# First five projection tiles of a decoder step fed with raw tokens: gain moved to their weights, token factor to their accumulators

### Which function is being tuned?

```python
def _layer(x, p_l, conv_buf, h0, attend, lw):
    ...
    h = _rmsnorm(x, norm_mix)          # x * rsqrt(mean(x*x) + eps) * norm_mix
    z = h @ w_in
    xr, gr, q, k, v, iq, ik, iw, ga, gb = jnp.split(z, _split_points(), axis=-1)
    ...
    x = x + (jax.nn.sigmoid(ga) * branch_a + jax.nn.sigmoid(gb) * branch_b) @ w_o
    ...
```

### Which lines change?

Raw tokens are turned, once, into `x` and into a rounded pair `r_hi`, `r_lo`; the five tiles of iq and ik multiply these. Their weight tiles are multiplied by the gain (a column per partition, `gainT`) before they are rounded: tile 0 in two halves, and 2, 3 and 4, by GpSimd, and tile 1 by VectorE. The sum of squares is taken over features, from `x`: ScalarE squares, VectorE adds chunks, and one product with ones puts each token's sum on all partitions. The token factor `rb` scales the five accumulators as VectorE reads them out. Meanwhile the normalized rows for the later units are made from `x` by VectorE (`normal_rows`, `normal_lo`) and ScalarE (`normal_hi`). GpSimd makes the second half of each tile of `x` as `r_hi + r_lo`. The second turning (jobs "x" and "xs") is gone. Cut to its core, removed functions left out where they stand in the section above:

```diff
     def w_in(kind, j, cols=P):
-        return (kind, j, [("w_in", 0, DC, W_AT[kind] + P * j, cols, "h", 0)])
+        operand = "r" if kind in ("iq", "ik") else "h"
+        return (kind, j, [("w_in", 0, DC, W_AT[kind] + P * j, cols, operand, 0)])
...
     jobs = [("h", TT, 0), ("h", TT, 1)] + [("h", t, k) for t in range(TT) for k in range(2)]
-    jobs += [("x", t, k) for t in range(TT) for k in range(2)] + ["xs", "prm"]
+    jobs += ["prm"]
...
-    xtok = place("xtok", [P, TT + 1, D], F32, "act_hi")
-    lines = place("lines", [NH, LW], F32, "act_hi", 22656)
+    xtok = place("xtok", [P, TT + 1, D], F32, "h_hi")
+    r_hi = place("r_hi", [P, DC, T], F32R, "qT")
+    r_lo = place("r_lo", [P, DC, T], F32R, "act_hi", 8704)
+    gain8 = place("gain8", [DC, P], F32, "tail")
+    gainT = place("gainT", [P, DC])
+    lines = place("lines", [NH, LW], F32, "vtok")
...
-    junk = place("junk", [P, D], F32, "iqT")
-    xn = place("xn", [P, TT + 1, D], F32, "qT")
...
                 if n >= len(UNITS):
                     return
-                _, _, (_, _, rc, _, cc, _, _) = UNITS[n]
-                act.wait_ge(w_loaded[n % RING], 16 * (n // RING + 1 + it))
+                _, _, (_, _, rc, _, cc, operand, _) = UNITS[n]
+                if operand != "r":
+                    act.wait_ge(w_loaded[n % RING], 16 * (n // RING + 1 + it))
+                elif n == 1:
+                    act.wait_ge(w_gain_v, 1)
+                else:
+                    act.wait_ge(w_gain_p, n + 1)
                 if n >= RING:
                     act.wait_ge(w_used, n - RING + 1 + 4 * it)
                 sc.copy(whi[:, n % RING, 0:rc, 0:cc], wraw[:, n % RING, 0:rc, 0:cc]).then_inc(w_hi, 1)
...
             def root(dst, src, signal):
                 sc.activation(dst, src, ACT.Sqrt).then_inc(signal, 1)
...
+            def raw_hi(t, k):
+                job = ("h", t, k)
+                got_job(act, job)
+                if k == 0:
+                    dst, src = turned(job, x)
+                    sc.copy(dst, src).then_inc(x_ok_a, 1)
+                dst, src = turned(job, r_hi)
+                sc.copy(dst, src).then_inc(h0_hi, 1)
+            def first_weights(k):
+                act.wait_ge(w_gain_p, k + 1)
+                chunks = slice(DC // 2 * k, DC // 2 * (k + 1))
+                sc.copy(whi[:, 0, chunks, :], wraw[:, 0, chunks, :]).then_inc(w_hi if k else w0_hi, 1)
+            def start_square(c):
+                if c == 0:
+                    act.wait_ge(x_ok_a, TT + 1)
+                elif c == DC // 2:
+                    act.wait_ge(x_ok_p, TT + 1)
+                if c >= 2:
+                    act.wait_ge(s_add, c - 1)
+                sc.activation(sqt[c % 2][:], x[:, c, :], ACT.Square).then_inc(s_sq, 1)
+            def start_root():
+                act.wait_ge(s_mean, 1)
+                root(rb[:], rb[:], s_root)
+                act.wait_ge(s_root, 1)
+                sc.copy(held[:, :, 0:HT], two(rb[:])).then_inc(s_root, 1)
+            def normal_hi(c):
+                act.wait_ge(hn_ok, c + 1)
+                sc.copy(h_hi[:, c, :], hmul[c % 2][:]).then_inc(hn_hi, 1)
             act.wait_ge(pool_const, 1)
             sc.activation(stat[:, 32:33], stat[:, 33:34], ACT.Sqrt)
...
+            for t in (TT, 0, 1, 2):
+                raw_hi(t, 0)
+                raw_hi(t, 1)
+            raw_hi(TT - 1, 0)
+            first_weights(0)
+            raw_hi(TT - 1, 1)
+            first_weights(1)
+            for c in range(DC // 2):
+                start_square(c)
             round_weights(1)
+            for c in range(DC // 2, DC):
+                start_square(c)
             round_weights(2)
...
+            start_root()
             round_weights(3)
             def decay_start():
             n = 0
             for t in tiles_of("iq"):
-                got_tile(act, t)
-                read_tile(sc.copy(two(iqT[:, t, :]), acc(t)), t)
+                if t < 2:
+                    for c in range(DC // 2 * t, DC // 2 * (t + 1)):
+                        normal_hi(c)
                 round_weights(n + RING)
                 n += 1
                 if n == 2:
                         dst = iks[:, 2 * k:2 * k + 2, :].rearrange("p b s -> p (b s)")
                         read_job(sc.copy(dst, bank(("iks", k))), ("iks", k))
             t = tiles_of("ik")[0]
-            got_tile(act, t)
-            link(sc.copy(two(ikw[0:HD + NH, :]), acc(t)[0:HD + NH]))
-            sc.copy(two(ik2[0:HD, :]), acc(t)[0:HD])
-            read_tile(sc.copy(two(ik2[HD:P, :]), acc(t)[0:HD]), t)
+            act.wait_ge(ik_ok, 1)
+            sc.copy(ik2[0:HD, :], ikw[0:HD, :])
+            read_tile(sc.copy(ik2[HD:P, :], ikw[0:HD, :]), t)
             round_weights(n + RING)
             n += 1
...
             v.memset(ones[:], 1.0).then_inc(ones_ok, 1)
...
+            dve.wait_ge(gain_col, 1)
+            v.tensor_copy(gainT[:], held[:, 0, 0:DC]).then_inc(gain_ok, 1)
+            halves = [("h", t, k) for t in start_order for k in range(2)]
+            def raw_lo(t, k):
+                job = ("h", t, k)
+                dve.wait_ge(h0_hi, halves.index(job) + 1)
+                dst, src = turned(job, r_lo)
+                hi, _ = turned(job, r_hi)
+                read_job(v.tensor_tensor(dst, src, hi.bitcast(F32), ALU.subtract), job)
+            def start_add(c):
+                dve.wait_ge(s_sq, c + 1)
+                if c == 0:
+                    ins = v.tensor_copy(sqacc[:], sqt[0][:])
+                else:
+                    dve.wait_ge(s_add, c)
+                    ins = v.tensor_tensor(sqacc[:], sqacc[:], sqt[c % 2][:], ALU.add)
+                ins.then_inc(s_add, 1)
+            def scaled_queries(j):
+                t = NTH[("iq", j, False)]
+                got_tile(dve, t)
+                read_tile(v.tensor_tensor(two(iqT[:, j, :]), two(rb[:]), acc(t), ALU.mult), t)
+            def normal_rows(c):
+                if c >= 2:
+                    dve.wait_ge(hn_hi, c - 1)
+                    dve.wait_ge(hn_lo, c - 1)
+                v.scalar_tensor_tensor(two(hmul[c % 2][:]), two(x[:, c, :]), gainT[:, c:c + 1], held[:, :, 0:HT],
+                                       ALU.mult, ALU.mult).then_inc(hn_ok, 1)
+            def normal_lo(c):
+                dve.wait_ge(hn_hi, c + 1)
+                v.tensor_tensor(h_lo[:, c, :], hmul[c % 2][:], h_hi[:, c, :].bitcast(F32), ALU.subtract)\
+                    .then_inc(hn_lo, 1)
+            for t in start_order:
+                raw_lo(t, 0)
+                raw_lo(t, 1)
+            dve.wait_ge(w_loaded[1], 16)
+            dve.wait_ge(gain_ok, 1)
+            v.tensor_tensor(wraw[:, 1, :, :], wraw[:, 1, :, :], gain_rows(P), ALU.mult).then_inc(w_gain_v, 1)
+            for c in range(DC):
+                start_add(c)
+            dve.wait_ge(s_sum, 1)
+            link(v.tensor_scalar(two(rb[:]), held[:, :, 0:HT], 1.0 / D, EPS, ALU.mult, ALU.add))
+            v.reciprocal(rb[:], rb[:]).then_inc(s_mean, 1)
+            dve.wait_ge(s_root, 1)
+            scaled_queries(0)
+            dve.wait_ge(s_root, 2)
+            for c in range(DC):
+                normal_rows(c)
+                if c >= 1:
+                    normal_lo(c - 1)
+                if c == DC // 2 - 1:
+                    scaled_queries(1)
+            normal_lo(DC - 1)
+            scaled_queries(2)
+            scaled_queries(3)
             for k in (1, 3):
                 got_job(dve, ("iks", k))
...
                         ins.then_inc(xc_ok, 1)
+            kw = HD + NH
+            t = FIRST_TILE["ik"]
+            got_tile(dve, t)
+            v.tensor_tensor(two(ikw[0:kw, :]), two(rb[0:kw, :]), acc(t)[0:kw], ALU.mult).then_inc(ik_ok, 1)
             got_job(dve, "ik")
-            kw = HD + NH
             src = bank("ik")[:, 0:(TT + 1) * kw].rearrange("p (t c) -> p t c", c=kw)
             link(v.tensor_copy(iktok[:, 0:TT, :], src[:, 0:TT, :]))
             read_job(v.tensor_copy(iktok[0:NS, TT, :], src[0:NS, TT, :]), "ik")
                 ins.then_inc(pool_step, 1)
                 pool.wait_ge(pool_step, steps[0])
+            def gained_weights(n, k=None):
+                cc = UNITS[n][2][4]
+                pool.wait_ge(w_loaded[n % RING], 16 * (n // RING + 1))
+                chunks = slice(0, DC) if k is None else slice(DC // 2 * k, DC // 2 * (k + 1))
+                w = wraw[:, n % RING, chunks, 0:cc]
+                g_.tensor_tensor(w, w, gain_rows(cc)[:, chunks, :], ALU.mult).then_inc(w_gain_p, 1)
+            def first_lower(k):
+                if k == 0:
+                    pool.wait_ge(w0_hi, 1)
+                elif k == 2:
+                    pool.wait_ge(w_hi, 1)
+                g_.tensor_tensor(wlo[:, 0, 2 * k:2 * k + 2, :], wraw[:, 0, 2 * k:2 * k + 2, :],
+                                 whi[:, 0, 2 * k:2 * k + 2, :].bitcast(F32), ALU.subtract)\
+                    .then_inc(w_lo if k == 3 else w_first, 1)
+            def raw_sum(t):
```

(102 more changed lines are left out.)

### Where does the old version spend its time?

One profiled execution on the slowest core, in us unless ns is written; L12 is line 12 of the kernel. 1 busy time (PEld: TensorE's weight loads), 2 busy tenths in 40 slices (PEclk: granted clock), 3 DMA queues, 4 the chain that ended last, 5 costly groups with the idle time before them and its releaser, 6 DMA issues.

```text
span 1030.5 us, 19288 instructions
## 1 busy us (share of the span) xinstructions
PE 1005.6 (98%) x7845; PEld 960.3 (93%) x7845; DVE 498.5 (48%) x780; ACT 421.1 (41%) x715; POOL 443.8 (43%) x301
## 2 busy tenths in 40 slices
PE   6999999999999999999999999999999999999997
PEld 4986998789999899899999999999999999999997
DVE  5126899588995335423554343333001333334475
ACT  5324233688985343333334322232122223233545
POOL 2423441176787445434532543333444333334440
PEclk9999999999999999999999999999999999999999
DMA  6633365542231344033262422322233232132502
GB/s 189 199 53 82 99 188 174 157 143 63 82 102 39 93 103 103 22 97 91 62 188 84 138 87 83 100 62 77 80 111 102 85 100 66 52 89 60 151 15 88
DMA packets 168751, 101.98 MB, mean 99 GB/s; under 512 B 12626, under 2 KB 160754, under 8 KB 168418
## 3 DMA queue, kind: packets, MB, share of 16 engines
q1 hardware_dynamic: 168674, 100.91, 34.6%
HBM read 93.26 MB, written 7.63 MB: 98 GB/s over the span
## 4 chain that ended last, share of the span: by engine, by line
PE 92%; DVE 2%; DMA 2%; ACT 2%; issue 1%; SPq 0%; POOL 0%; DVEq 0%; ACTq 0%; POOLq 0%
PE psD L1942 81%; PE psX L1890 2%; PE psX L2137 1%; PE psX L2206 1%; PE held L2230 1%; PE held L1890 1%; PE psD L2334 1%; PE psX L2024 1%; DMA x<-x_saved 1%; DMA wraw<-in_w_in 0%; DVE xn L1179 0%; DMA xtok<-in_x_prompt 0%; PE held L2094 0%; PE held L2151 0%; DMA ptok<-in_p_sample 0%
## 5 line engine op out<-in xcount | busy, mean ns | idle before, releaser
L1734 POOL TENSOR_TENSOR wlo<-wraw,whi 128x1024 fp32r<-128x1024 f32 (+4 forms) x216 | 387.9, 1808 | 509.8 <-ACT whi L636 504.7
L1942 PE MATMUL psD<-h_hi,whi 128*128 128x272 f32 (+1 forms) x1584 | 337.3, 294 | 0.6 <-POOL wlo L1734 0.5
L1942 PE MATMUL psD<-h_hi,wlo 128*128 128x272 f32 (+1 forms) x1584 | 328.9, 289 | 0.0
L1942 PE MATMUL psD<-h_lo,whi 128*128 128x272 f32 (+1 forms) x1584 | 328.3, 289 | 0.0
L1942 PEld LDWEIGHTS psD<-h_hi,whi 128*128 128x128 f32 (+1 forms) x1584 | 249.9, 189 | 12.1 <-issue 9.1
L636 ACT CAST whi<-wraw 128x1024 fp32r<-128x1024 f32 (+4 forms) x165 | 154.9, 939 | 239.6 <-PE psD L1942 220.6
L1942 PEld LDWEIGHTS psD<-h_lo,whi 128*128 128x128 f32 (+1 forms) x1584 | 249.7, 189 | 0.0
L1942 PEld LDWEIGHTS psD<-h_hi,wlo 128*128 128x128 f32 (+1 forms) x1584 | 248.5, 189 | 0.0
L1942 PE MATMUL psD<-act_hi,whi 128*128 128x272 f32 x672 | 140.6, 290 | 0.9 <-DVE act_lo L1499 0.5
L1942 PE MATMUL psD<-act_hi,wlo 128*128 128x272 f32 x672 | 139.1, 288 | 0.0
L1942 PE MATMUL psD<-act_lo,whi 128*128 128x272 f32 x672 | 138.6, 288 | 0.0
(11 more groups left out here) (282 smaller groups left out, 1003.8 us busy)
## 6 DMA issues: line engine op xcount, KB each, us to landing
wraw<-in_w_in SPq DMA_DIRECT2D x48, 512.0 KB, 4.5
wraw<-in_w_ffn_gate SPq DMA_DIRECT2D x22, 512.0 KB, 3.8
wraw<-in_w_ffn_up SPq DMA_DIRECT2D x22, 512.0 KB, 3.8
wraw<-in_w_ffn_down SPq DMA_DIRECT2D x16, 384.0 KB, 3.3
wraw<-in_w_ffn_down SPq DMA_DIRECT2D x16, 320.0 KB, 3.2
kpg<-in_cache_k SPq DMA_DIRECT2D x16, 256.0 KB, 3.0
wraw<-in_w_rnn_out SPq DMA_DIRECT2D x8, 512.0 KB, 4.5
wraw<-in_w_o SPq DMA_DIRECT2D x8, 512.0 KB, 6.2
```

Of the source, the lines that this page charges most:

```text
L1734: ins = g_.tensor_tensor(wlo[:, s, r0:r1, 0:cc], wraw[:, s, r0:r1, 0:cc], whi[:, s, r0:r1, 0:cc].bitcast(F32), ALU.subtract)
L1942: ins = te.matmul(psD[0:cc, b0 + half, 0:HT], w[:, s, c, 0:cc], m[:, k0 + c, HT * half:HT * (half + 1)], start=(part == 0 and c == 0 and w ...
```

### What were the times without the change?

| what | value |
|---|---|
| median of 3 runs | 1031.86 us (1031.24 to 1032.01) |
| the profiled execution | span 1030.5 us |
| TensorE matmul busy | 1005.6 us, 98% of the span |
| TensorE weight load busy | 960.3 us, 93% |
| VectorE busy | 498.5 us, 48% |
| ScalarE busy | 421.1 us, 41% |
| GpSimd busy | 443.8 us, 43% |
| TensorE in the first of 40 slices (25.8 us each) | 6 tenths busy |
| granted clock of TensorE in all 40 slices | 9 (90% or more of full speed) |
| share of TensorE in the chain that ended last | 92% |

### Faster or slower?

Change in run time: +0.84%.

The change made the kernel slower: 1040.99 us (1040.54 to 1041.35, 4 runs) against 1031.93 (1031.24 to 1033.31, 4 runs), ratio 1.0084 with a 95% interval of 1.0069 to 1.0098. The forecast was 1024.4.

A forecast was written before the change was run, and what follows sets the result against it. The front was taken as bound by a chain over token tiles, the rest by TensorE. Terms: 3.9 + 5.8 - 1 - 1 - 0.3 = 7.4 us less at the fifth unit, kept to the end: 1024.4 us, range 1021.5 to 1028.

The forecast's parts named there:

- The first product near 18.7 us, 3.9 earlier: Kernel front: four token tiles and the first weight piece from 5.9 us give TensorE's first product 3.9 us earlier than 22.58.
- The bank cycle of about 3.1 us a tile: Kernel front: two turns per token tile share two banks; with two first-half reads, about 3.1 us against about 3.4 before.
- 5.8 us of second turning removed: TensorE between 33.73 and 39.53 us: turning the raw tokens a second time disappears, 5.8 us less.
- The eight squares and adds end about 1 us after the first unit: Squares and sums made during the first unit: they end about 1 us after it, a 1 us cost.
- One sum product costs about 1 us: TensorE after the first unit: the added product that sums the squares costs about 1 us.
- Reciprocal with scaling and root hides under unit 1: After the sum product: long reciprocal (3.55 us) with scaling and root, about 5.2 us, hides under unit 1's 6.1 us.
- Normal rows about 1.45 us a chunk, finished with unit 3, at most 0.3 us late: VectorE during units 1 to 3: normal rows at about 1.45 us a chunk just finish with unit 3, perhaps 0.3 late.
- What is gained by the fifth unit is kept to the end: From the fifth unit on: later transfers hang on TensorE's own progress, so the 7.4 us gain stays to the end.
- A time on the other side, if VectorE's reciprocal, normal rows and late reads held units 2, 3 and the fifth for some 12 us: Units 2, 3 and fifth: VectorE's chain holds them some 12 us, giving 1036 us; chance of slower 0.05.

### Why was the prediction wrong?

The main cause: VectorE's running sum of squares read both of its inputs from SBUF, where the tiles lie, while GpSimd worked on the weight tiles there. The last four adds took 2.24, 2.69, 2.24 and 2.68 us in place of 0.74, so the product that sums the squares started at 36.00 us, 8.76 us after TensorE was ready for it, and everything behind it moved back. With the running sum kept in PSUM, where the accumulator banks lie, and nothing else changed, the adds took 0.73 us with GpSimd just as busy, and the kernel took 1031.45 us instead of 1040.99. With GpSimd made to pause until the last add, they took 0.74 us where they had always been, and the time was 1033.46. With GpSimd's instructions cut in quarters, they took 0.96 us, and the time was 1034.0. A second, smaller loss of some 4 us lay in the order of ScalarE's program, ahead of the fifth unit, the tile of ik.

Point by point (units are counted from 0 where a number follows: unit 1 is the second tile of iq; the fifth unit is the tile of ik):

- *The first product near 18.7 us, 3.9 earlier.* Right: 18.48 against 22.57 before. The bank cycle of about 3.1 us a tile was 3.07 (turns at 8.68, 11.74 and 14.81).
- *5.8 us of second turning removed.* Right in kind, and kept: with the sums in PSUM and ScalarE's order changed, the fifth unit started 6.3 us earlier than in the kernel before (7.4 were forecast) and the time was 1027.44, 4.9 us under the kernel before beside it. That this lies inside the range of 1021.5 to 1028 does not make the forecast right: it is the time of another kernel.
- *The eight squares and adds end about 1 us after the first unit.* This step failed; the wait was 8.76 us. The forecast gives no price for an add, and no wait for GpSimd. Adds that did not wait bear its 1 us out: with the sums in PSUM they took 0.73 us and TensorE waited 0.86. What it left out is that the add has two SBUF inputs beside a busy GpSimd. The trace of the kernel before showed both prices, three groups of VectorE instructions with two SBUF inputs of 128x544 (count, shortest/median/longest ns, first and last start):

```profile
L1534 DVE TENSOR_TENSOR sqacc<-sqacc,sqt x19: 709/719/2939, 534.0 to 1010.6; 128x544 f32<-128x544 f32 x19
L1586 DVE TENSOR_TENSOR sg<-sg,rb x22: 724/726/728, 574.4 to 899.1; 128x544 f32<-128x544 f32 x22
L1596 DVE TENSOR_TENSOR act_lo<-hmul,act_hi x20: 1632/2325/2465, 592.6 to 904.9; 128x544 f32 x14, 128x544 fp32r<-128x544 f32 x6
```

  The first group is the very add, for a later normalization: 0.71 us at 561.67 us with GpSimd idle, 2.83 at 991.69 while GpSimd worked from 991.18 to 993.93. The subtract of the third group took 2.46 us at 592.57 while GpSimd worked from 592.06 to 594.45; the products of the second at 574.36, 586.31, 598.34 and 610.36 us ran between two of GpSimd's instructions. The same engine and shape at two prices was the sign to ask what else ran.
- *One sum product costs about 1 us.* 2.15 us, because TensorE had waited and its granted clock was 0.50; 1.16 us in the run with the sums in PSUM, at 1.00. The slow clock then also stretched the next unit: its pairs of products took 0.66 us until 41.6 and 0.41 after. Sum product and unit 1 together took 9.84 us, against 7.10 with the sums in PSUM.
- *Reciprocal with scaling and root hides under unit 1.* Right: it took 5.0 us from the sum product's end, and the first accumulator was read at 43.23, while unit 1 ran until 45.8; with the sums in PSUM, at full clock, at 33.88 and until 34.8.
- *Normal rows about 1.45 us a chunk, finished with unit 3, at most 0.3 us late.* The rows did: they took about 1.5 us each where GpSimd was idle and more where it was not (one lowering took 2.47 us), and the last ended at 59.07 us, 0.3 behind unit 3 (0.6 with the sums in PSUM). But 0.3 us is not what stood behind them: the loss ahead of the fifth unit was some 4 us, and not VectorE's. ScalarE rounds these rows, and in its program order a table load, two activations and three roundings stood between the last of them and the read of the index pages (cached index keys, which TensorE turns behind unit 3) that TensorE waited for (3.48 us). Reading the pages ahead of the table load, the activations and two of the roundings gave back 4.0 us with the sums in PSUM and 4.3 without; with both, TensorE took 5.3 us from the first page turn to the fifth unit, as in the kernel before. VectorE's order cost something too: with the sums in PSUM, TensorE waited 1.18 us ahead of unit 3 for VectorE to read an accumulator, which it does in the middle of the rows. That a program's order on an engine off the critical path becomes a wait, once one of its early steps comes late, was not looked for.
- *What is gained by the fifth unit is kept to the end.* Nearly: a lag of 7.6 us there was 8.8 in the FFN. In the run with both losses taken away, 6.3 us of lead were 5.1 at the FFN. Most of the difference went at the load of a small input behind attention (`ptok`), which was 3.29 us long in the chain before, 4.29 in the changed kernel and 4.05 in that run. Why it was longer was not tested.
- *A time on the other side, if VectorE's reciprocal, normal rows and late reads held units 2, 3 and the fifth for some 12 us.* The kernel did get slower, but not by this path: the reciprocal hid under unit 1 and units 2 and 3 ran without a wait. The loss lay ahead of the reciprocal, and behind unit 3 in ScalarE's order.

The Trainium skill, SBUF — State Buffer, "Who interferes with whom", states the rule: a VectorE instruction with two SBUF inputs contends with a GpSimd instruction that reads SBUF, and the ports that the two share are held as an exclusive lock. The traces agree: each late add ended 0.6 us after a GpSimd instruction, and with one PSUM input the adds took 0.73 us beside it.

What the change would have brought without the two losses is shown by the run that removed both, with the sums in PSUM and the page reads moved forward: 1027.44 us, 0.9944 of the kernel before (0.9926 to 0.9962). As it was made, the 9.9 us that left the front (4.1 at the start, 5.8 of turning) were outweighed by 8.8 us of waiting for the sums, by the sum product and the slow clock behind it, and by some 4 us at the index pages.

### What carries over to other kernels?

Before work is moved to VectorE, ask for each of its instructions how many inputs lie in SBUF and what GpSimd does at that moment: here a chain of adds with two SBUF inputs advanced one add per GpSimd instruction, and moving the running sum to PSUM gave back 9.5 us. Price an instruction from one with the same operand places under the same neighbours, not from one of the same shape, and look at the longest of a group, not at its median alone: the very add stood in the kernel before with a median of 719 ns and a longest of 2939. When a step on a side engine is made later, read on in that engine's program: what stands behind the step, and whom does it feed?

### What did the runs show of the hardware?

- The wait is for a whole instruction. Against GpSimd instructions of 128x1024 an add of 128x544 with two SBUF inputs took 2.24 to 2.69 us, against the same work in quarters 0.96, against an idle GpSimd or with one input in PSUM 0.72 to 0.74.
- It runs both ways: GpSimd's low part of 128x1024 took 2.82 us beside the two-input adds and 2.38 beside the adds on PSUM; its gain 2.38 and 1.90.
- During 8.76 us without work TensorE's granted clock fell to 0.50; it was 0.51 over the next 6 us of work, and 1.00 over the 4 us after that. With the sums in PSUM it was 1.00 from 23 to 46 us.
- The first products after the start ran slowly in every kernel: pairs took 0.65 to 0.66 us, as they did later at a granted clock of 0.50, and 0.41 from 21.7 us on in the changed kernel and from 26.8 in the kernel before. The traces hold no record of the clock ahead of 21.4 and 26.8 us, and a view prints 1.00 there for want of one.
